# The norm of a layer's begin in two passes, and the products of the high part put first

## What was changed

`normed` becomes one VectorE instruction per stream that multiplies by the factor and the root at once; `modulated` is gone; `rounded` adds the shift while it writes `hh`, one instruction per stream; `rest` adds the shift again while it subtracts `hh`, one instruction per stream. For the first two output tiles TensorE waits for `hh` of tile `k`, makes three of the six groups of products that need only `hh`, then waits for `hl`; tile b = 0 is finished after the fourth group, b = 1 after the sixth.

```diff
--- before.py
+++ after.py
@@ -884,7 +884,7 @@
         epsc = ph.sb("epsc", [P, 1])
         sq, by_cos, turned, swapped, rstd = qraw[:, 0], qraw[:, 1], kraw[:, 0], kraw[:, 1], kraw[:, 0]
         cos, sin, rot = low[:, 0], low[:, 1], low[:, 2:4]
-        names = ("par", "w0", "w1", "in", "wv", "cos", "sin", "sw", "mean", "root", "spr", "rstd", "fac", "z", "hf", "nhi", "nlo",
+        names = ("par", "w0", "w1", "in", "wv", "cos", "sin", "sw", "mean", "root", "spr", "rstd", "fac", "z", "nhi", "nlo",
                  "hi", "lo", "mm", "ev", "sum", "rt", "rc", "wide", "sp6", "spread", "bycos", "turn", "added", "qr", "st0", "st1",
                  "wvh", "wvl", "vmm", "vev", "vst0", "vst1", "dve", "gains", "lam", "lps", "lexp", "q")
         S = {n: ph.sem(n) for n in names}
@@ -989,17 +989,18 @@
                                      ident[:], start=True, stop=True)
                 last.then_inc(S["spr"], 1)
                 for k in range(KD):
-                    pe.wait_ge(S["nlo"], k + 1)
-                    for b in range(2):
-                        if k == 0:
-                            pe.wait_ge(S["hi"], b + 1)
-                        for n, (w, x) in enumerate(((fwh, hh), (fwh, hl), (fwl, hh))):
-                            if k == 0 and n == 2:
-                                pe.wait_ge(S["lo"], b + 1)
-                            for dst, cols in chunks(banks(b)):
-                                last = pe.matmul(dst, w[:, b, k, :], x[:, k, cols], start=(k == 0 and n == 0),
-                                                 stop=(k == KD - 1 and n == 2))
-                        if k == KD - 1:
+                    pe.wait_ge(S["nhi"], k + 1)
+
+                    for b, w, x in ((0, fwh, hh), (0, fwl, hh), (1, fwh, hh), (0, fwh, hl), (1, fwh, hl), (1, fwl, hh)):
+                        if k == 0 and x is hh:
+                            pe.wait_ge(S["hi" if w is fwh else "lo"], b + 1)
+                        if x is hl and b == 0:
+                            pe.wait_ge(S["nlo"], k + 1)
+                        for dst, cols in chunks(banks(b)):
+                            last = pe.matmul(dst, w[:, b, k, :], x[:, k, cols], start=(k == 0 and w is fwh and x is hh),
+                                             stop=(k == KD - 1 and (b, w is fwl) in ((0, False), (1, True)) and
+                                                   (x is hl) == (b == 0)))
+                        if k == KD - 1 and (b, w is fwl, x is hl) in ((0, False, True), (1, True, False)):
                             last.then_inc(S["mm"], 1)
 
                 def queries(t, half):
@@ -1082,15 +1083,13 @@
                         act.wait_ge(S["mm"], t - 1)
                     nc.scalar.copy(fwh[:, t % 2], raws[t % 2][:]).then_inc(S["hi"], 1)
 
-                def modulated(k):
+                def rounded(k):
+
                     act.wait_ge(S["z"], k + 1)
                     for st, cols in streams:
-                        nc.scalar.activation(xk(k)[:, cols], xk(k)[:, cols], ACT.Identity, bias=mod[:, k, st:st + 1],
-                                             scale=fac[:, k, st:st + 1]).then_inc(S["hf"], 1)
-
-                def rounded(k):
-                    act.wait_ge(S["hf"], 2 * k + 2)
-                    nc.scalar.copy(hh[:, k], xk(k)).then_inc(S["nhi"], 1)
+                        last = nc.scalar.activation(hh[:, k, cols], xk(k)[:, cols], ACT.Identity, bias=mod[:, k, st:st + 1],
+                                                    scale=1.0)
+                    last.then_inc(S["nhi"], 1)
 
                 def evict(t):
                     b = t % 2
@@ -1129,13 +1128,9 @@
                 act.wait_ge(S["spr"], 1)
                 nc.scalar.copy(three(rstd), ps[:, 0:3, 0:CH]).then_inc(S["rstd"], 1)
                 act.wait_ge(S["fac"], 2)
-                modulated(0)
                 rounded(0)
                 high(1)
-                modulated(1)
                 for k in range(1, KD):
-                    if k + 1 < KD:
-                        modulated(k + 1)
                     rounded(k)
                 act.wait_ge(S["gains"], 2)
                 high(2)
@@ -1195,15 +1190,22 @@
                 dve.tensor_copy(gains[:, HEADS:NQ], pr("k_g").to_broadcast([P, HEADS])).then_inc(S["gains"], 1)
                 dve.tensor_tensor(lam[0:DH, 0:2], pr("lam_q", DH), pr("lam_k", DH), ALU.mult).then_inc(S["lam"], 1)
                 chain(dve.tensor_tensor(gain[:], pr("subln_g"), pr("one_less"), ALU.mult))
+                dve.wait_ge(S["fac"], 2)
                 dve.wait_ge(S["rstd"], 1)
 
                 def normed(k):
                     dve.wait_ge(s_x[k], 16)
-                    dve.tensor_tensor(xk(k), xk(k), rstd, ALU.mult).then_inc(S["z"], 1)
+                    for st, cols in streams:
+                        last = dve.scalar_tensor_tensor(out=xk(k)[:, cols], in0=xk(k)[:, cols], scalar=fac[:, k, st:st + 1],
+                                                        in1=rstd[:, cols], op0=ALU.mult, op1=ALU.mult)
+                    last.then_inc(S["z"], 1)
 
                 def rest(k):
                     dve.wait_ge(S["nhi"], k + 1)
-                    dve.tensor_tensor(hl[:, k], xk(k), hh[:, k].bitcast(F32), ALU.subtract).then_inc(S["nlo"], 1)
+                    for st, cols in streams:
+                        last = dve.scalar_tensor_tensor(out=hl[:, k, cols], in0=xk(k)[:, cols], scalar=mod[:, k, st:st + 1],
+                                                        in1=hh[:, k, cols].bitcast(F32), op0=ALU.add, op1=ALU.subtract)
+                    last.then_inc(S["nlo"], 1)
 
                 def value_low(k):
                     dve.wait_ge(S["wvh"], k + 1)
```

## What the kernel has to compute

```python
def rms_norm(x, g):
    y = xf * lax.rsqrt(jnp.mean(xf * xf, axis=-1, keepdims=True) + NORM_EPS)
    return y * g

def trunk_layer(x, cond, p, ...):
    mod = jax.nn.silu(cond) @ p['w_ada'] + p['b_ada']
    shift, scale, gate = jnp.split(mod[:, None, :], 3, axis=-1)
    h = rms_norm(x, p['norm_g']) * (1.0 + scale) + shift
    proj = h @ p['w_in']          # q, k, v and ten further parts, then three mixers
    ...
    return x + gate * out, kv
```

## Baseline

| what | value |
|---|---|
| median of three runs | 3576.94 us |
| the profiled execution | 3582.64 us, span 3580.7 us |
| TensorE busy in the span | 3272.8 us (91%) |
| VectorE, ScalarE, GpSimd busy | 1842.6, 1083.8, 803.6 us |
| mean granted TensorE clock | 0.955 |
| `normed` and `rest`, each 16 times, median | 1358 and 1354 ns |
| `rounded`, 16 times, median | 1140 ns |
| first products of a layer, 144 matmuls | 450.8 to 478.5 us and 2027.8 to 2054.9 us |

### Profiler output for the unedited kernel

How to read it: one execution, slowest core, us unless ns; L and a number is a source line. 1 busy time by engine, 2 the same in 40 slices (tenths; PEclk the granted TensorE clock), 3 DMA queues, 4 the chain that set the end, 5 groups by cost and what they waited for, 6 DMA issues and landing times. The chain is left out here.

```text
span 3580.7 us, 47822 instructions
## 1 busy us (share of the span) xinstructions
PE 3272.8 (91%) x18210; PEld 3025.6 (84%) x18210; DVE 1842.6 (51%) x2365; ACT 1083.8 (30%) x1722; POOL 803.6 (22%) x405
## 2 busy tenths in 40 slices
PE   2588899999999999988999799999999999889999
PEld 1366699899998999966899797999999999867999
DVE  7766342445445674177552332544544762387451
ACT  2244342344444112122221332444442122122211
POOL 3223121121222121122122221122122111122223
PEclk6689999999999999999999899999999999999999
DMA  6466634434433443376544523443443444466534
GB/s 208 151 201 202 219 134 131 117 92 123 130 107 112 162 167 127 110 244 214 175 161 144 179 92 116 130 126 95 124 129 122 162 137 139 156 208 206 190 130 168
DMA packets 226222, 540.86 MB, mean 151 GB/s; under 512 B 40181, under 2 KB 98294, under 8 KB 224663
## 3 DMA queue, kind: packets, MB, share of 16 engines
q1 hardware_dynamic: 219126, 513.19, 43.3%
q10 hardware_dynamic: 6912, 25.17, 2.8%
HBM read 403.05 MB, written 162.28 MB: 158 GB/s over the span
## 5 line engine op out<-in xcount | busy, mean ns | idle before, releaser
L2156 PE MATMUL ps<-hh,w_high 128*128 128x384 f32 x1152 | 412.9, 358 | 15.5 <-ACT attn_fout L2341 8.3
L2156 PE MATMUL ps<-hh,w_low 128*128 128x384 f32 x1152 | 389.3, 338 | 0.0
L2156 PE MATMUL ps<-hl,w_high 128*128 128x384 f32 x1152 | 388.4, 337 | 0.0
L1377 PE MATMUL ps<-hh,w_high 128*128 128x384 f32 x1344 | 310.6, 338 | 7.2 <-PEq L116 7.2
L1377 PE MATMUL ps<-hl,w_high 128*128 128x384 f32 x1344 | 306.2, 335 | 0.0
L1377 PE MATMUL ps<-hh,w_low 128*128 128x384 f32 x1344 | 306.1, 335 | 0.0
L2521 DVE TENSOR_REDUCE attn_nmax<-ps 128x1 f32<-128x1280 f32 x144 | 194.2, 1353 | 185.0 <-PE ps L2200 185.0
L2156 PEld LDWEIGHTS ps<-hh,w_high 128*128 128x128 f32 x1152 | 217.9, 189 | 39.5 <-ACT attn_fout L2341 16.1
L1377 PEld LDWEIGHTS ps<-hh,w_high 128*128 128x128 f32 x1344 | 240.1, 189 | 11.7 <-POOLq L1476 7.8
L1377 PEld LDWEIGHTS ps<-hl,w_high 128*128 128x128 f32 x1344 | 240.6, 188 | 0.0
L1377 PEld LDWEIGHTS ps<-hh,w_low 128*128 128x128 f32 x1344 | 240.3, 188 | 0.0
(11 more groups left out here) (301 smaller groups left out, 7272.3 us busy)
## 6 DMA issues: line engine op xcount, KB each, us to landing
tables<-in_dft_conv SPq DMA_DIRECT2D x64, 512.0 KB, 4.1
gates<-attn_fout SPq DMA_DIRECT2D x144, 192.0 KB, 1.9
branch_gate<-gates SPq DMA_DIRECT2D x48, 576.0 KB, 4.0
w_raw<-in_w_mg ACTq DMA_DIRECT2D x48, 512.0 KB, 4.0
mixin_grow<-in_w_ada SPq DMA_DIRECT2D x48, 512.0 KB, 3.7
conv_dh<-tables SPq DMA_DIRECT2D x96, 256.0 KB, 3.0
conv_dl<-tables SPq DMA_DIRECT2D x96, 256.0 KB, 3.3
aux<-qk SPq DMA_DIRECT2D x80, 288.0 KB, 6.1
```

The source lines that it names most:

```text
L1377: last = pe.matmul(dst, w[:, b, k, :], x[:, k, cols], start=(k == 0 and n == 0), stop=(k == KD - 1 and n == 2))
L2156: last = pe.matmul(ps[:, X_BANK, 0:CH], w[:, j % 2, k, :], x[:, k, (c % 3) * CH:(c % 3 + 1) * CH], start=(k == 0 and n == 0), stop=(k == K ...
```

## A guess before measuring

TensorE was taken to bound the kernel once begun, idling at each layer's begin for VectorE's first remainder. Terms 2.5 + 1.3 - 1.0, about 3 us net of 3576.9, gave 3573.8 us, range 3569.5 to 3577.5.

## Timing with the edit

The kernel needs nearly the same time, 0.16% more.

The changed kernel took 3587.8 us (median of 18 runs, 3579.46 to 3591.12) and the kernel before 3581.44 us (18 runs, its first three among them, 3574.36 to 3588.77): ratio 1.0016, 95% interval 1.001 to 1.0022. With more runs the level of the kernel before came out 4.5 us above the 3576.94 us of its first three.

The account below looks back on a forecast made before the run.

Parts of the forecast that it names:

- TensorE would start earlier: At each layer's begin, nine of k = 0's eighteen matmuls may start some 5.8 us (second layer) and 2.6 us (first) earlier.
- the first remainder would hardly come earlier: VectorE's first remainder expected at 2027 to 2028 in the second layer (2027.8 before), 451 to 453 in the first.
- The step that failed first: Second layer's begin: GpSimd's 2.42 us stretched VectorE's first remainder to 3.53 us; early matmuls win about 2 to 3 us.
- the sum: Both layers' begins and hand-overs: 2.5 + 1.3 - 1.0, about 3 us net of 3576.9, or 0.1%.
- GpSimd's work would come about 1 us sooner and still meet the remainder: In the new order, GpSimd's weight remainder comes about 1 us sooner and still meets VectorE's first remainder.
- The step that failed next: Tile 0's last matmul stands 0.5 us nearer the end; TensorE waits for its eviction, so each layer gives back about 0.5 us.
- The rival named for a slowdown: VectorE's split passes let GpSimd in; later remainders starve TensorE 4 to 5 us a layer, about 3585 us; slower chance 0.05.
- the time would stay within 0.2%: Whole kernel: chance 0.84 within 0.2%, against 0.11 faster and 0.05 slower by over 0.2%.

## Looking back

### Why the prediction was wrong

In what follows a layer's begin is the time from TensorE's first matmul of the stage to its first matmul of the third output tile, the hand-over is the pause just ahead of that matmul, and the stretch behind it ends where attention begins. The remainder is `hl`, the low part of the normalised input that VectorE writes (`rest`); GpSimd writes the remainder of each weight tile once ScalarE has cast that tile.

The main cause of the slowdown is the norm in two passes, together with the new order of products. With the new order alone, on the old norm, the kernel took 3579.81 us (0.9992 of the kernel before, 0.9983 to 1.0001); the whole change, on the same chip, 3587.55 us. Of these 7.7 us one trace of each shows 6.0: the two begins are 1.3 and 1.6 us longer, and the stretches behind them 1.6 and 1.5 us. The norm alone, on the old order, took 3586.04 us against 3583.47 before (ratio 1.0008, 0.9999 to 1.0017), which is not clear of the noise.

Against the kernel before the change loses 6.4 us by the medians of 18 runs each (ratio 1.0016, 1.001 to 1.0022). The begins and the stretches behind them add up to 416.4 us as the mean of two traces of it and to 413.4 as that of three of the kernel before, so 3.0 us are seen in the traces; with the second and third traces of before alone and the second of the changed kernel it is 4.9 us (417.1 less 412.2). What is missing to 6.4 us is left open: the rest of the span, which the change does not touch, lay between 3164.2 and 3169.1 us over the ten traces of all variants, and single runs of one kernel differ by 12 to 14 us.

What the two-pass norm does at a begin: ScalarE has one pass less ahead of the second weight cast, so GpSimd's remainder of that weight tile starts 9.7 to 10.0 us after the begin, for 11.0 to 11.6 before. VectorE has no pass less ahead of its own first remainder; in the first layer it starts it at 10.3 us, for 10.1 to 10.6 before. So GpSimd now comes first. In five of six begins of the kernel before VectorE's first remainder went first and took 1.35 us. GpSimd's work met VectorE there too, but on its next pass, which took 3.56 us for 1.36, and TensorE did not wait for that one (kernel before, first begin):

```profile
450.39 2.62 POOL L1164 TENSOR_TENSOR w_low<-w_raw,w_high 128x1024 fp32r<-128x1024 f32 x1 [5.15 <-ACT w_high L1083]
450.67 3.56 DVE L1202 TENSOR_TENSOR low<-low,aux 128x1152 f32<-128x1152 f32 x1
```

With the two-pass norm the meeting falls on the remainder, or on the pass ahead of it, and that takes 3.6 to 3.8 us: in each of the four begins traced of the changed kernel, and in all six of the variants that keep this norm and do not hold GpSimd back. On the old norm it did so in one begin of eight. TensorE's nine early matmuls then end in a second wait of 1.7 and 3.0 us. In the second layer, against the second trace of the kernel before, the matmuls that need the remainder start 3.2 us later, the nine that are already done save 2.2 us, and the longer pause at the hand-over costs 0.5 us: 1.5 us longer in all (42.87 for 41.34).

The Trainium skill, page "SBUF — State Buffer", section "Who interferes with whom", says that a VectorE instruction with two SBUF inputs and a GpSimd instruction that reads SBUF exclude each other, the later one being blocked, and that issue order decides who is blocked; both orders show here (VectorE 1.35 us and GpSimd 3.27 when VectorE starts 0.33 us ahead, VectorE 3.53 and GpSimd 2.42 when it starts 0.11 us behind). Where the recorded starts lay within 0.04 us of each other, in three begins, the one recorded as the earlier was the one that paid, so the trace does not tell the issue order that closely.

This reading has a limit that a run showed. With GpSimd held until the first remainder was done, that remainder was early again, but the meeting only moved on. In the first layer GpSimd's work took 5.11 us and TensorE waited 2.86 us for it; in the second VectorE's next pass paid, and TensorE waited 0.21 us for GpSimd and 0.9 us in all for later remainders. The clock fell behind both hand-overs, and the kernel was no faster (3585.91 us, ratio 1.0015, 1.0006 to 1.0024). So this wait does not undo the loss; the likely reading is that with the shorter ScalarE chain both engines want these microseconds, and TensorE needs both results for its first tile. That VectorE's passes grew from 1.36 to about 1.53 us in two pieces was not tried apart; in the first layer the first remainder's start did not move with it, and no wait on a later remainder shows in the changed kernel.

Point by point:

- That TensorE would start earlier, by about 2.6 us in the first layer and 5.8 us in the second, held: it idled 5.17 us for 7.79 and 4.77 for 11.07.
- That the first remainder would hardly come earlier held only against the one trace used: it ended at about 2027.3 us in the second layer (2027 to 2028 forecast) and, counted from the begin of the stage, 2.0 us later than before in the first, inside the 1 or 2 us that were allowed for it. Against the two further traces of the kernel before it came 2.0 to 2.5 us later in the first layer and 2.9 to 3.3 us later in the second, where the prediction had put nothing.
- The step that failed first is the yardstick. The prediction read VectorE's 3.53 us in the second layer's begin as a property of the kernel, and counted a gain of 2 to 3 us upon it. It was a meeting lost by 0.11 us: in two more traces of the kernel before the remainder took 1.35 and 1.36 us and the begin 41.3 and 41.5 us for 44.2. Against 44.2 the change wins 1.3 us (42.9); against 41.4 it loses 1.5, where the sum had 2.5 us won. In the first layer 0.5 to 2 us were forecast less 0.5 given back; measured are 41.7 us against 41.2 to 41.8, nothing. That GpSimd's work would come about 1 us sooner and still meet the remainder was foreseen; that it seldom met the remainder before was not.
- The step that failed next is the hand-over. The longer pause was forecast at 0.5 us and measured so (2.40 to 2.45 us for 1.88 to 1.89). Not in the sum was that the granted clock falls behind it, which lengthened the stretch behind from 164.8 to about 166.4 us in three of four hand-overs of the changed kernel and in none of six of the kernel before. Why it falls is not settled. With tile 0's products of the last k put ahead of tile 1's the pause was 1.88 and 2.13 us and the clock fell in both layers; with the new order alone it was 2.64 and 2.41 us and it fell in neither; with TensorE waiting once ahead of the first product it fell in one of two. It was seen in 8 of 10 hand-overs where both parts of the change are in, and in none of 10 where at most one is.
- The rival named for a slowdown, later remainders that starve TensorE for 4 to 5 us a layer, is not what happened: in the changed kernel TensorE waited for no later remainder, and what the traces show of the slowdown sits in the first tile and behind the hand-over. That the rival's 3585 us lies near the measured time is luck.
- The forecast of 3573.8 us missed by 14.0: 4.5 of it is the level of the kernel before, taken from three runs; 9.5 is the change itself, forecast at -3.1 and measured at +6.4. That the time would stay within 0.2%, given a chance of 0.84, is what came; the sign is what failed.

### What to carry to other kernels

When work is taken off one engine's chain, ask which other work on that engine follows it and whom that wakes: here it woke GpSimd just ahead of the moment when VectorE had to make the piece that TensorE waits for. A meeting of two engines can be there all along and cost nothing, as long as it falls on work that nobody waits for. A meeting whose two starts lie within a few tenths of a microsecond, as in the second layer here, can go either way, so its length in one trace is no yardstick for a change of a few microseconds; a second trace of the unchanged kernel is worth its run. Of two parts joined in one change, try each alone: here one lay on the faster side and the other took it back.

### What the runs showed of the hardware

- In the begins traced the later of VectorE and GpSimd paid when one pass met GpSimd's work and their starts lay 0.11 us or more apart: the same GpSimd work took 2.42 us when first and 3.27 us when it started 0.33 us behind one VectorE pass. When it started between the two pieces of a pass it went either way: once GpSimd paid, 5.11 us beside two passes, and twice VectorE's second piece did. Closer starts did not tell: with the new order alone, in the second begin, GpSimd is recorded 0.02 us ahead and paid:

```profile
2023.79 3.62 POOL L1165 TENSOR_TENSOR w_low<-w_raw,w_high 128x1024 fp32r<-128x1024 f32 x1 [5.46 <-ACT w_high L1084]
2023.81 1.35 DVE L1207 TENSOR_TENSOR hl<-low,hh 128x1152 fp32r<-128x1152 f32 x1
```

- A pause of 1.88 us in TensorE's work was followed by the lower clock at one hand-over (tile 0's last products put ahead of tile 1's, first layer), and a pause of 2.64 us at another was not (the new order alone, first layer): length alone did not tell. The rows behind the first show three matmuls in 1.16 us instead of 0.68:

```profile
482.64 1.01 PE L1019 MATMUL ps<-hh,w_high 128*128 128x384 f32 x3 [1.88 <-ACT aux L1106]
483.45 1.16 PE L1019 MATMUL ps<-hl,w_high 128*128 128x384 f32 x3
```

and behind the second the higher level from the first rows on:

```profile
483.30 0.76 PE L1016 MATMUL ps<-hh,w_high 128*128 128x384 f32 x3 [2.64 <-ACT aux L1105]
483.89 0.68 PE L1016 MATMUL ps<-hl,w_high 128*128 128x384 f32 x3
```
